# One instruction or two to split a weight chunk into high and low parts

### What is the reference?

```python
for i in range(DEPTH):                                  # 2
    proj = rmsnorm(x, norm_g[i, 0]) @ w_in[i]           # 1024 x 7168
    ...                                                 # conv, RG-LRU, differential attention
    merged = sigmoid(g_a) * (y_a @ w_proj_a[i]) + sigmoid(g_b) * (y_b @ w_proj_b[i])
    x = x + rmsnorm(merged @ w_out[i], norm_g[i, 1])
    h = rmsnorm(x, norm_g[i, 2])
    # even layer: one SwiGLU of 3584; odd layer: top 2 of 8 SwiGLU experts of 3584
    f = swiglu(h, ...) if i % 2 == 0 else moe_swiglu(h, ...)
    x = x + rmsnorm(f, norm_g[i, 3])
    gate = sigmoid(rmsnorm(x, norm_g[i, 4]) @ ple_w_gate[i])
    x = x + rmsnorm(gate * (p[i] @ ple_w_proj[i]), norm_g[i, 5])
```

### What was edited?

A chunk is split by one 128x2048 instruction on ScalarE and one on VectorE. The ScalarE instruction waits for both halves of the buffer to be read and adds 2 to `s_hi`; the VectorE instruction waits for that and adds 2 to `s_lo`. TensorE and the DMA queue are as before.

```diff
--- before.py
+++ after.py
@@ -488,11 +488,9 @@
 
             def hi(b, jobs=0):
                 act.wait_ge(s_w[b % RAW], 16 * (b // RAW + 1) + 16 * (FFN // RAW) * jobs)
-                for e in range(2):
-                    if not (isinstance(jobs, int) and b + FFN * jobs < SPL):
-                        act.wait_ge(s_pe, 2 * (b - SPL) + e + 1 + 2 * FFN * jobs)
-                    r = slice(HC * e, HC * e + HC)
-                    nc.scalar.activation(whi[b % SPL][:, r], raw[b % RAW][:, r], ACT.Copy).then_inc(s_hi, 1)
+                if not (isinstance(jobs, int) and b + FFN * jobs < SPL):
+                    act.wait_ge(s_pe, 2 * (b - SPL) + 2 + 2 * FFN * jobs)
+                nc.scalar.activation(whi[b % SPL][:, :], raw[b % RAW][:, :], ACT.Copy).then_inc(s_hi, 2)
 
             def gcol(layer, n, t):
                 i = (layer * N_NORMS + n) * KT + t
@@ -718,10 +716,8 @@
                 for n in range(2):
                     nb = b + n + SPL
                     act.wait_ge(s_w[nb % RAW], 16 * (nb // RAW + 1) + 32 * it)
-                    for e in range(2):
-                        act.wait_ge(s_pe, 2 * (b + n) + e + 1 + 24 * it)
-                        r = slice(HC * e, HC * e + HC)
-                        nc.scalar.activation(whi[nb % SPL][:, r], raw[nb % RAW][:, r], ACT.Copy).then_inc(s_hi, 1)
+                    act.wait_ge(s_pe, 2 * (b + n) + 2 + 24 * it)
+                    nc.scalar.activation(whi[nb % SPL][:, :], raw[nb % RAW][:, :], ACT.Copy).then_inc(s_hi, 2)
                     if n == 0 and isinstance(s, int) and s == 0:
                         root(1)
                 q = (b - FFN0) // 2 % 2
@@ -831,11 +827,9 @@
                 return B[n][:, :].rearrange("p (t s) -> p t s", t=2)
 
             def lo(b, jobs=0):
-                for e in range(2):
-                    dve.wait_ge(s_hi, 2 * b + e + 1 + 2 * FFN * jobs)
-                    r = slice(HC * e, HC * e + HC)
-                    v.tensor_tensor(wlo[b % SPL][:, r], raw[b % RAW][:, r], whi[b % SPL][:, r].bitcast(F32),
-                                    ALU.subtract).then_inc(s_lo, 1)
+                dve.wait_ge(s_hi, 2 * b + 2 + 2 * FFN * jobs)
+                v.tensor_tensor(wlo[b % SPL][:, :], raw[b % RAW][:, :], whi[b % SPL][:, :].bitcast(F32),
+                                ALU.subtract).then_inc(s_lo, 2)
 
 
             for s, n in ((f_g, 2), (f_a, 2), (m_a, 2), (m_tl, 1), (m_y1, 1)):
@@ -1155,11 +1149,9 @@
                 fs, fa = (t[:, q, :].rearrange("p (t s) -> p t s", t=2) for t in (FS, FA))
                 for n in range(2):
                     nb = b + n + SPL
-                    for e in range(2):
-                        dve.wait_ge(s_hi, 2 * nb + e + 1 + 24 * it)
-                        r = slice(HC * e, HC * e + HC)
-                        v.tensor_tensor(wlo[nb % SPL][:, r], raw[nb % RAW][:, r], whi[nb % SPL][:, r].bitcast(F32),
-                                        ALU.subtract).then_inc(s_lo, 1)
+                    dve.wait_ge(s_hi, 2 * nb + 2 + 24 * it)
+                    v.tensor_tensor(wlo[nb % SPL][:, :], raw[nb % RAW][:, :], whi[nb % SPL][:, :].bitcast(F32),
+                                    ALU.subtract).then_inc(s_lo, 2)
                     if n == 0:
                         if isinstance(s, int) and s == 0:
                             inverse(1)
```

### Where does the old version spend its time?

One profiled execution on the slowest core, in us unless ns is written; L12 is line 12 of the kernel. 1 busy time (PEld: TensorE's weight loads), 2 busy tenths in 40 slices (PEclk: granted clock), 3 DMA queues, 4 the chain that ended last, 5 costly groups with the idle time before them and its releaser, 6 DMA issues.

```text
span 1988.6 us, 31656 instructions
## 1 busy us (share of the span) xinstructions
PE 1905.3 (96%) x11662; PEld 1695.6 (85%) x11662; DVE 1617.2 (81%) x1966; ACT 1294.1 (65%) x1614; POOL 14.7 (1%) x33
## 2 busy tenths in 40 slices
PE   7999999999979999989999999999999999999986
PEld 6988989999969989987888888888888888888876
DVE  6898758665478889757989989899898998989975
ACT  6657545444455556545777777777777787777763
POOL 1000000000000000000000000000000000000000
PEclk8999999999989999997999999999999999999997
DMA  9543554555543444535999999999999999999950
GB/s 286 170 149 127 171 170 149 191 183 181 187 129 115 151 147 135 183 127 172 354 349 345 364 338 353 346 347 365 337 353 347 351 362 332 355 352 346 360 178 22
DMA packets 277093, 496.10 MB, mean 249 GB/s; under 512 B 9010, under 2 KB 128660, under 8 KB 277012
## 3 DMA queue, kind: packets, MB, share of 16 engines
q1 hardware_dynamic: 276304, 493.81, 71.6%
q0 software_dynamic: 384, 1.05, 0.2%
q10 hardware_dynamic: 324, 0.12, 0.0%
HBM read 493.90 MB, written 1.05 MB: 249 GB/s over the span
## 4 chain that ended last, share of the span: by engine, by line
PE 81%; DVE 12%; ACT 5%; issue 1%; DMA 1%; SPq 0%; ACTq 0%; DVEq 0%
PE bank L1359 72%; DVE wlo L837 4%; PE bank L1682 2%; PE bank L1689 2%; ACT whi L495 1%; PE bank L1750 1%; DVE T L926 1%; PE bank L1440 1%; PE bank L1482 1%; ACT SC L641 1%; DVE Q L881 1%; DVE XSUM L862 1%; DMA raw<-in_w_in_dram 1%; DVE RIN L935 0%; DVE SC L962 0%
## 5 line engine op out<-in xcount | busy, mean ns | idle before, releaser
L837 DVE TENSOR_TENSOR wlo<-raw,whi 128x1024 fp32r<-128x1024 f32 x880 | 1053.9, 1222 | 232.1 <-ACT whi L495 211.1
L495 ACT ACTIVATE whi<-raw 128x1024 fp32r<-128x1024 f32 x880 | 924.8, 1059 | 410.3 <-PE bank L1359 404.8
L1359 PE MATMUL bank<-HH,whi 128*128 128x256 f32 x1392 | 401.0, 288 | 3.5 <-DVE HL L991 3.0
L1359 PE MATMUL bank<-HL,whi 128*128 128x256 f32 x1392 | 390.4, 280 | 0.0
L1359 PE MATMUL bank<-HH,wlo 128*128 128x256 f32 x1392 | 390.3, 280 | 0.0
L1359 PE MATMUL bank<-whi,XGH 128*128 128x512 f32 x896 | 363.8, 406 | 1.3 <-DVE XGL L1295 1.3
L1359 PE MATMUL bank<-whi,XGL 128*128 128x512 f32 x896 | 352.4, 393 | 0.0
L1359 PE MATMUL bank<-wlo,XGH 128*128 128x512 f32 x896 | 350.2, 391 | 0.0
L1359 PEld LDWEIGHTS bank<-HH,whi 128*128 128x128 f32 x1392 | 263.5, 189 | 8.4 <-issue 6.9
L1359 PEld LDWEIGHTS bank<-HL,whi 128*128 128x128 f32 x1392 | 265.6, 191 | 3.6 <-issue 2.9
L1359 PEld LDWEIGHTS bank<-HH,wlo 128*128 128x128 f32 x1392 | 264.3, 190 | 0.0
(11 more groups left out here) (309 smaller groups left out, 2416.1 us busy)
## 6 DMA issues: line engine op xcount, KB each, us to landing
raw<-in_moe_w_gate_dram SPq DMA_DIRECT2D x112, 1024.0 KB, 5.2
raw<-in_moe_w_up_dram SPq DMA_DIRECT2D x112, 1024.0 KB, 5.3
raw<-in_moe_w_down_dram SPq DMA_DIRECT2D x112, 1024.0 KB, 5.1
raw<-in_w_in_dram SPq DMA_DIRECT2D x56, 1024.0 KB, 5.1
raw<-in_ffn_w_gate_dram SPq DMA_DIRECT2D x14, 1024.0 KB, 5.0
raw<-in_ffn_w_up_dram SPq DMA_DIRECT2D x14, 1024.0 KB, 5.0
raw<-in_ffn_w_down_dram SPq DMA_DIRECT2D x14, 1024.0 KB, 5.0
raw<-in_w_proj_a_dram SPq DMA_DIRECT2D x8, 1024.0 KB, 5.1
```

The lines of the kernel that those rows point to most:

```text
L495: nc.scalar.activation(whi[b % SPL][:, r], raw[b % RAW][:, r], ACT.Copy).then_inc(s_hi, 1)
L837: v.tensor_tensor(wlo[b % SPL][:, r], raw[b % RAW][:, r], whi[b % SPL][:, r].bitcast(F32), ALU.subtract).then_inc(s_lo, 1)
L1359: ins = mm(dst, a, b, start=start and n == 0, stop=stop and n == 2, skip_group_check=True)
```

### How fast was the old version?

| | |
|---|---|
| median of 3 runs | 1980.12 us (1978.26 to 1985.45) |
| profiled execution, its span | 1988.6 us, mean granted clock 0.976 |
| busy: PE, PEld, DVE, ACT | 96%, 85%, 81%, 65% |
| chain that ended last, by engine | PE 81%, DVE 12%, ACT 5%, issue 1%, DMA 1% |
| the same, by line | matmuls at L1359 72%, DVE `wlo` at L837 4%, ACT `whi` at L495 1% |
| idle of ACT before L495, and what ended it | 410.3 us, of which 404.8 by PE |
| DVE's other work in the expert stage, one 128x512 operation (L1310) | 681 ns |
| ACT table load at the start of each expert job (L778) | 8 of 1283 ns |

### What happened to the run time?

Run time went up by 1.7%.

The changed kernel takes 2011.15 us in the median (2008.59 to 2025.81, 4 runs), the kernel before 1980.20 (1978.26 to 1985.45, 4 runs beside them). That is 31 us slower, outside the range of 1974 to 2008 us. The ratio worked out from all these runs, not from the two medians alone, is 1.0172, with a 95% interval of 1.0136 to 1.0208.

What follows compares the result with a forecast made beforehand. The prediction took TensorE, busy for 900 of 900 us, to bound the expert stage. It summed 1980 us, 4 for the expert jobs and 5 for the net loss at places elsewhere to about 1989 us, range 1974 to 2008.

Steps and rivals of the forecast that it cites:

- In the experts less work on ScalarE and VectorE buys nothing: Expert stage: TensorE is busy for 900 of 900 us, so less work on the other two engines shortens nothing.
- the slack of the ring of three buffers: Expert stage: slack in a chunk buffer's return falls from 4.1 to 0.8 us and holds in most chunks.
- up to 1 us is lost at the start of a job: Start of an expert: the ring breaks, costing up to about 1 us in each of 8 jobs, some 4 us.
- the loss is at four to six places: Mixers and dense layer: heads and norms queue behind a split ending about 1.9 us after TensorE; net loss 4 to 8 us.
- Where VectorE is behind, 0.2 us per chunk is won: Mixers and dense layer: where VectorE is behind, the change wins 0.2 us per chunk.
- A buffer that comes back later costs nothing: A whole chunk returns after about 4.7 us against TensorE's two chunks, 5.5 us; in mixers and dense layer the ring holds.
- The saved work: Each chunk's split: one instruction instead of two halves saves about 0.2 us on each of ScalarE and VectorE.

Runs made afterwards that it cites:

- late start alone: Kernel before, all instructions in two halves; only VectorE's first half also waits for both halves of ScalarE: 2013.23 us, ratio 1.0169.
- late release alone: Kernel before, two halves on both engines; ScalarE's first half also waits for TensorE to finish the whole chunk: 1995.78 us, ratio 1.0054.
- both late waits: Kernel before, all in halves; ScalarE's first half waits for TensorE's whole chunk, VectorE's first half for ScalarE's whole chunk: 2025.41 us, ratio 1.0206.

### Why was the prediction wrong?

The direction was right, the size was not: 1989 us was forecast, a loss of 9, and 2011 was measured, a loss of 31.

**Main cause.** VectorE starts its part of the split later behind ScalarE: it waits for a 128x2048 instruction where it waited for one of 128x1024. In the two mixers ScalarE and VectorE form a loop: VectorE can't go on with its step before its `wlo`, ScalarE can't do its exponentials (in the attention part) or its rounding of the merged result (at the end) before VectorE's part of that step, and the next `whi` stands behind those in ScalarE's program order. One instruction instead of two takes away the overlap of the two engines inside the chunk. With VectorE's wait alone made later, all instructions kept in halves, the kernel took 2013.23 us against 1981.20 of the kernel before beside it; with both engines' halves put back in the mixers alone, and one instruction per chunk elsewhere, it took 1981.29, 0.998 of the kernel before. The timeline of the kernel before, in the attention part of mixer 0, ScalarE and then VectorE (start, duration, and in brackets idle before):

```profile
160.88 0.40 ACT L636 ACTIVATE SC<-SC,AMX 128x128 f32<-128x128 f32 x1 [3.56 <-DVE AMX L965]
...
163.81 2.01 ACT L495 ACTIVATE whi<-raw 128x1024 fp32r<-128x1024 f32 x2
169.21 0.41 ACT L636 ACTIVATE SC<-SC,AMX 128x128 f32<-128x128 f32 x1 [3.39 <-DVE AMX L965]
...
172.15 2.00 ACT L495 ACTIVATE whi<-raw 128x1024 fp32r<-128x1024 f32 x2
```

```profile
164.91 2.36 DVE L837 TENSOR_TENSOR wlo<-raw,whi 128x1024 fp32r<-128x1024 f32 x2 [2.48 <-ACT whi L495]
...
173.24 2.36 DVE L837 TENSOR_TENSOR wlo<-raw,whi 128x1024 fp32r<-128x1024 f32 x2 [0.82 <-ACT whi L495]
```

ScalarE waits 3.56 us for VectorE's maxima (L965), does its exponentials and copies, and starts `whi` at 163.81. VectorE has stood idle for 2.48 us and starts at 164.91, 1.10 after ScalarE. The step takes 8.33 us (164.91 to 173.24). The changed kernel at the same step:

```profile
164.60 0.40 ACT L634 ACTIVATE SC<-SC,AMX 128x128 f32<-128x128 f32 x1 [4.37 <-DVE AMX L959]
...
167.53 1.92 ACT L493 ACTIVATE whi<-raw 128x2048 fp32r<-128x2048 f32 x1
173.79 0.40 ACT L634 ACTIVATE SC<-SC,AMX 128x128 f32<-128x128 f32 x1 [4.34 <-DVE AMX L959]
...
176.72 1.92 ACT L493 ACTIVATE whi<-raw 128x2048 fp32r<-128x2048 f32 x1
```

```profile
169.55 2.29 DVE L831 TENSOR_TENSOR wlo<-raw,whi 128x2048 fp32r<-128x2048 f32 x1 [3.40 <-ACT whi L493]
...
178.74 2.29 DVE L831 TENSOR_TENSOR wlo<-raw,whi 128x2048 fp32r<-128x2048 f32 x1 [1.74 <-ACT whi L493]
```

VectorE starts 2.02 us after ScalarE (167.53 to 169.55), and the step takes 9.19 us, 0.86 more: VectorE starts 0.92 us later behind ScalarE, since it waits for 1.92 us of work instead of 1.06, and its own piece is 0.07 us shorter (2.29 against 2.36 for two halves). Both engines are idle for part of these steps, so saved work counts only where it lies on the loop, and that is the 0.07 us. Of the eight attention steps of mixer 0, four grow by 0.85 us and one by 0.71; the other three stay within 0.1 us.

At the end of a mixer, where the two branches are merged, the loop goes over from TensorE to these two engines. Before, ScalarE and VectorE:

```profile
261.37 0.63 ACT L683 ACTIVATE YAH<-SGB 128x512 fp32r<-128x512 f32 x1 [2.61 <-DVE SGB L1084]
261.91 1.05 ACT L495 ACTIVATE whi<-raw 128x1024 fp32r<-128x1024 f32 x1
263.14 1.06 ACT L495 ACTIVATE whi<-raw 128x1024 fp32r<-128x1024 f32 x1 [0.18 <-PE bank L1359]
```

```profile
257.55 2.47 DVE L837 TENSOR_TENSOR wlo<-raw,whi 128x1024 fp32r<-128x1024 f32 x2 [0.26 <-ACT whi L495]
...
262.99 2.47 DVE L837 TENSOR_TENSOR wlo<-raw,whi 128x1024 fp32r<-128x1024 f32 x2 [0.26 <-ACT whi L495]
```

The changed kernel there, ScalarE and then VectorE:

```profile
271.49 0.63 ACT L681 ACTIVATE YAH<-SGB 128x512 fp32r<-128x512 f32 x1 [3.75 <-DVE SGB L1078]
272.03 1.90 ACT L493 ACTIVATE whi<-raw 128x2048 fp32r<-128x2048 f32 x1
277.68 0.63 ACT L681 ACTIVATE YAH<-SGB 128x512 fp32r<-128x512 f32 x1 [3.75 <-DVE SGB L1078]
278.21 1.90 ACT L493 ACTIVATE whi<-raw 128x2048 fp32r<-128x2048 f32 x1
```

```profile
267.84 2.29 DVE L831 TENSOR_TENSOR wlo<-raw,whi 128x2048 fp32r<-128x2048 f32 x1 [1.18 <-ACT whi L493]
...
274.03 2.29 DVE L831 TENSOR_TENSOR wlo<-raw,whi 128x2048 fp32r<-128x2048 f32 x1 [1.19 <-ACT whi L493]
```

Before, ScalarE's second half still waits 0.18 us for TensorE, and a chunk takes 5.44 us, TensorE's 48 matmuls at 113 ns. After, `whi` starts with no wait for TensorE, VectorE waits 1.19 us for it, ScalarE then waits 3.75 us for VectorE, and a chunk takes 6.19 us. TensorE no longer sets the time. In mixer 1 three such chunks grow by 0.54 us each (5.65 to 6.19).

The same loop stands outside the mixers too, in the gates of the embedding after the dense layer, where three chunks grow by 0.86 us each. VectorE there, before and then after:

```profile
585.01 2.36 DVE L837 TENSOR_TENSOR wlo<-raw,whi 128x1024 fp32r<-128x1024 f32 x2 [1.65 <-ACT whi L495]
...
591.00 2.36 DVE L837 TENSOR_TENSOR wlo<-raw,whi 128x1024 fp32r<-128x1024 f32 x2 [1.64 <-ACT whi L495]
```

```profile
584.16 2.29 DVE L831 TENSOR_TENSOR wlo<-raw,whi 128x2048 fp32r<-128x2048 f32 x1 [2.58 <-ACT whi L493]
...
591.01 2.29 DVE L831 TENSOR_TENSOR wlo<-raw,whi 128x2048 fp32r<-128x2048 f32 x1 [2.57 <-ACT whi L493]
```

These 2.6 us lie between the dense layer and mixer 1. With the halves put back in the mixers alone they stay (6.85 us a chunk there as well), and that kernel is still no slower than the one before.

Part of the loss in mixer 1 may be a consequence by way of TensorE's clock; this is argued, not shown. The wait view of the changed kernel, from 640 to 880 us, has among its rows (total, times, longest):

```profile
PE bank L1351 <- DVE YAL L1080: 4.6, 2, 4.4
...
PE bank L1351 <- DVE HL L985: 3.6, 2, 2.9
```

TensorE waits 2.9 us, up to 842.9, and 4.4 us, up to 874.1, at the end of the merge part; in the kernel before, the longest of these two kinds of wait are 1.5 and 0.9 us. From 800 to 880 us, the kernel before and then the changed one had these granted clocks (the third number from the end):

```profile
800.00:880.00 80.00, 75.94 (x629) 74.81 (x629) 51.01 (x53) 39.60 (x48) 0.00 (x0) 1.00 0.54 177
```

```profile
800.00:880.00 80.00, 71.75 (x567) 70.97 (x566) 48.68 (x40) 33.55 (x28) 0.00 (x0) 0.91 0.48 158
```

A mean of 0.91 is 14 us at the lower level, 1.2 GHz (80 x 0.09 / 0.5). They are two stretches, one from about the end of each of these waits (0.55 over 842.8 to 849.6 us, 0.53 over 873.2 to 880.1), and TensorE can lose up to 7 us in them. How much of the 19 us between the dense layer and the end of mixer 1 that is, no run took apart.

**Step by step.**

- *In the experts less work on ScalarE and VectorE buys nothing, since TensorE is busy throughout.* Right: 900 of 900 us before and after.
- *In the experts the slack of the ring of three buffers falls from 4.1 to 0.8 us and mostly holds; up to 1 us is lost at the start of a job, 4 us in all.* The ring held, and the 4 us weren't there: seven jobs took 887.7 us before and 888.0 after. With one instruction per chunk everywhere but in the mixers the kernel took 1981.29 us, 0.998 of the one before.
- *In the mixers the loss is at four to six places, net 4 to 8 us.* This is the term that failed. It was right that work queued behind the split comes later there, but it was sized as a few single delays of up to 1.9 us behind TensorE. What had no price is that VectorE starts later behind ScalarE, in loops in which TensorE isn't the one waited for. The loss was 13 us by the end of mixer 0, and 19 more between the end of the dense layer and the end of mixer 1; VectorE's late start alone, with nothing else changed, cost 32 us in the medians. The steps that repeat (0.71 to 0.85 us in five attention steps of each mixer, 0.75 and 0.54 per merge step, 0.86 in the embedding) add up to about 6 of the 13 us and 8 of the 19. The rest is in single places before, between and behind them, which weren't followed one by one.
- *Where VectorE is behind, 0.2 us per chunk is won.* Right in sign but too large where VectorE has no idle time before `wlo`: steps of 6.78 us before the attention part became 6.71. Wrong for the attention steps that grew, most of which have an idle VectorE before `wlo` (up to 2.5 us) until ScalarE's first half is done. It was in the profile, as 232.1 us of idle time before this group with 211.1 ended by `whi`, some 89 of them in the two mixers, and no term of the sum was made of it.
- *A buffer that comes back later costs nothing while TensorE's two chunks of slack cover it, and a little in the mixers.* With ScalarE's wait for TensorE's whole chunk alone, all instructions in halves, the kernel took 1995.78 us, 0.54% more (interval of the ratio 1.0031 to 1.0076). These 8 to 10 us are near the 4 to 8 that the prediction allowed outside the experts; the late start is what it left out.

The saved work was sized about right: 0.2 us per chunk and engine for instructions that stand alone. Back to back two halves take 2.01 us on ScalarE and 2.36 on VectorE, against 1.92 and 2.29, so where the loop binds it is 0.09 and 0.07. The Trainium skill, in "VectorE: DVE Perf Modes", section "The TRN2 errata — SBUF-src ops pay a fixed extra latency per instruction", says that an instruction pays a fixed cost once however large it is, and advises large tiles for that. Its formula for a float32 `tensor_tensor` add, (N + 151) / 0.96, gives estimates of 1224 and 2291 ns; the traces have 1222 and 2290 for the subtract, and agree. By that rule alone the change should have helped. The kernel was 1.7% slower: the rule counts an engine's work and not who waits for the first result.

### What carries over to other kernels?

Where two engines hand a buffer to each other, the first piece of the producer is what the consumer waits for: making it longer can add the difference to each turn of a loop that goes through both, even if both engines do less work. Look at the consumer's idle time before the instruction, and at what ended it, stage by stage. If it is idle there and the producer isn't waiting for a third engine, put the added length of the first piece into the sum once per such step, as a lower bound: here these steps made up about half of the loss. A stage where a third engine is busy throughout, here the experts, can take the coarser form without harm.

### What did the runs show of the hardware?

TensorE has two steady paces at full granted clock for the same matmuls of the dense layer: 936 or 937 of 128x256 in 110 us (117.5 ns each) in the profiled executions of the kernel before, of the late release alone, of VectorE in one instruction, of one instruction in the mixers only, and of both late waits; 973 (113.1 ns) in those of the changed kernel, of halves in the mixers only, and of the late start alone. In each of these traces one pace holds through the dense layer. Both stand in one execution too, in its different parts: a merge chunk of 48 matmuls took 5.44 us in mixer 0 and 5.65 in mixer 1, in the kernel before as with halves in the mixers only, though their dense layers differ in pace. The pace of the dense layer doesn't follow the form of the instructions: the late start alone has halves on both engines like the kernel before, and the other pace. Over the dense layer it makes 9 us, and the times of the kernel before come in two groups that far apart. What sets it stays open. The Trainium skill, in "TensorE: Matmul & The Clock Gate", section "Back-to-back issue gap", gives for an isolated matmul a gap of N / 2.4 + 2.5 ns at full clock, an estimate of 109 ns for these 256 columns; the traces, with a weight load for each matmul, have 113 and 118.
